# Contiguous layouts for x and the routing weights, their reload and the output matrix on the scalar queue, and a reordered step before the experts

### Which function is being tuned?

```python
def _layer(x, c, ...):
    mod = (silu(c) @ w_ada + b_ada)                 # six vectors per sequence
    h = rmsnorm(x, g_attn_norm) * (1 + sc1) + sh1
    u, q, k, v = split(h @ w_in, 4)                 # 512 columns each
    y_pool = pool_mix(u_ext, ...)                   # windowed means, small matmuls
    y_attn = attend(q, k, v)                        # block-sparse attention
    x = x + gt1 * (concat([y_pool, y_attn]) @ w_out)
    h2 = rmsnorm(x, g_ffn_norm) * (1 + sc2) + sh2
    # experts: top-1 of 4 groups, then top-2 of the 8 experts in that group
    return x + gt2 * hier_moe(h2, ...), k, v, u_ext[:, -15:]
```

### What does the change do?

- The host lays out `x`, and the routing weights, so that each partition's data is one contiguous run (16 KB, 2 KB and 2 KB), where it was many rows of 2 KB or 256 bytes.
- The reload of `x`, the routing weights, their bias and the first part of `w_out` are issued from ScalarE's queue after batch 3, `w_out` first, and no longer from SyncE's queue in the stream of keys and values. The second part of `w_out` is issued by ScalarE right after the last result of the prompt's attention is copied.
- The second half of the output product starts one point later (batch 6, "v" 0), and its steps, the squares, the sums and the norm that follow are moved over to later points of batches 6 and 7; the scaling of the prompt's tokens is done at two points instead of four.
- Behind batch 7, ScalarE runs one small Sqrt before it waits for the samples' output product; the samples' norm and routing scores come before any token is turned into rows; all ten turns stand after the last routing score, each row's store right after its two copies.

```diff
-            xT = d["xT"].rearrange("(k p) t -> p k t", p=128)
-            sp.dma_start(xP[:, :, :], xT[:, :, 0:NP]).then_inc(s["x_in"], 16)
-            sp.dma_start(xS[:, :, :], xT[:, :, NP:NT]).then_inc(s["x_in"], 16)
+            sp.dma_start(wbuf[:, :], d["xP"]).then_inc(s["x_in"], 16)
+            sp.dma_start(uxr[:, NT:NT + KT * NS], d["xS"]).then_inc(s["x_in"], 16)
...
-                    if b == 4 and c == 7:
-
-                        sp.wait_ge(s["zP"], 16)
-                        sp.wait_ge(s["ypool_out"], 4)
-                        sp.wait_ge(s["normed"], 10)
-                        sp.dma_start(xP[:, :, :], xT[:, :, 0:NP]).then_inc(s["x_back"], 16)
-                        sp.dma_start(xS[:, :, :], xT[:, :, NP:NT]).then_inc(s["x_back"], 16)
-                        sp.dma_start(wrt, d["w_route"].rearrange("(k p) n -> p k n", p=128)).then_inc(s["x_back"], 16)
-                        sp.dma_start(brt, d["b_route"]).then_inc(s["x_back"], 16)
-                        sp.dma_start(ring[:, 4 * U:5 * U], w_out[0]).then_inc(s["wo_full0"], 16)
...
-                    if b == 6 and c == 3:
-
-                        sp.wait_ge(s["p_valued"], 16)
-                        sp.dma_start(ring[:, 5 * U:6 * U], w_out[1]).then_inc(s["wo_full1"], 16)
...
-        mix_at = {(6, "q", 7): 0, (6, "v", 1): 1, (6, "v", 3): 2, (6, "v", 5): 3,
-                  (6, "v", 7): 4, (7, "q", 1): 5, (7, "q", 3): 6, (7, "q", 5): 7}
-        square2_at = {(6, "v", 0): 0, (6, "v", 2): 1, (6, "v", 4): 2, (6, "v", 6): 3,
-                      (6, "e", 0): 4, (7, "q", 2): 5, (7, "q", 4): 6, (7, "q", 6): 7}
-        sum2_at = {(6, "v", 2): 0, (6, "v", 4): 1, (6, "v", 6): 2, (6, "v", 7): 3,
-                   (7, "q", 0): 4, (7, "q", 3): 5, (7, "q", 5): 6, (7, "q", 7): 7}
+        mix_at = {(6, "v", 0): 0, (6, "v", 2): 1, (6, "v", 4): 2, (6, "v", 6): 3,
+                  (7, "q", 0): 4, (7, "q", 2): 5, (7, "q", 4): 6, (7, "q", 7): 7}
+        square2_at = {(6, "v", 1): 0, (6, "v", 3): 1, (6, "v", 5): 2, (6, "v", 7): 3,
+                      (7, "q", 1): 4, (7, "q", 3): 5, (7, "q", 5): 6, (7, "s", 0): 7}
+        sum2_at = {(6, "v", 2): 0, (6, "v", 4): 1, (6, "v", 6): 2, (7, "q", 1): 3,
+                   (7, "q", 2): 4, (7, "q", 4): 5, (7, "q", 6): 6, (7, "v", 0): 7}
...
             act.wait_ge(s["normed"], 10)
+
+            act.dma_start(ring[:, 4 * U:5 * U], d["w_out"][0]).then_inc(s["wo_full0"], 16)
+            act.dma_start(wbuf[:, :], d["xP"]).then_inc(s["x_back"], 16)
+            act.dma_start(uxr[:, NT:NT + KT * NS], d["xS"]).then_inc(s["x_back"], 16)
+            act.dma_start(uxr[:, 1536:1536 + KT * 64], d["w_route"]).then_inc(s["x_back"], 16)
+            act.dma_start(brt, d["b_route"]).then_inc(s["x_back"], 16)
             act.dma_start(o["kT"].rearrange("(j p) t -> p j t", p=128)[:, :, 0:NP], kP[:, :, :]).then_inc(s["stored"], 16)
             act.dma_start(o["v"][0:NP, :].rearrange("(r p) n -> p r n", p=128), vP[:, :, :]).then_inc(s["stored"], 16)
...
+                        if e == 15:
+
+                            act.dma_start(ring[:, 5 * U:6 * U], d["w_out"][1]).then_inc(s["wo_full1"], 16)
...
-                if (b, kind, c) == (7, "v", 1):
+                if (b, kind, c) == (7, "v", 2):
                     act.wait_ge(s["sums2"], 1)
                     act.activation(rms2[:, :], B[2][:, 0:4], ACT.Sqrt, scale=1.0 / D, bias=C["eps"]).then_inc(s["rooted2"], 1)
...
+            act.activation(rms2[:, 0:1], rms2[:, 1:2], ACT.Sqrt)
             act.wait_ge(s["mixS"], 1)
             act.activation(zoS, B[7][:, :], ACT.Copy).then_inc(s["mixS_copied"], 1)
-            act.wait_ge(s["route_parts"], 1)
-            act.activation(zr[:, 0:NP], B[6][:, :], ACT.Copy).then_inc(s["route_copied"], 1)
             act.wait_ge(s["res1S"], 2)
             act.wait_ge(s["stored"], 5 * 16)
             act.activation(sqS, xS, ACT.Square).then_inc(s["sqS_done"], 1)
+            act.wait_ge(s["route_parts"], 1)
+            act.activation(zr[:, 0:NP], B[6][:, :], ACT.Copy).then_inc(s["route_copied"], 1)
+            act.wait_ge(s["sumS_out"], 1)
+            act.activation(rS, B[2][:, NS:2 * NS], ACT.Sqrt, scale=1.0 / D, bias=C["eps"]).then_inc(s["rootS"], 1)
+            act.wait_ge(s["routeS"], 1)
+            act.activation(zr[:, NP:NT], B[7][:, 0:NS], ACT.Copy).then_inc(s["routeS_copied"], 1)
 
             def tok_out(t):
                 r = min(128, NT - 128 * (t // 2))
@@ -758,18 +755,10 @@
                 act.wait_ge(s["h2_out"], 2 * t + 2)
                 act.dma_start(h2d[256 * t:256 * t + 2 * r, :].rearrange("(p h) n -> p (h n)", h=2),
                               h2tok[0:r, t, :]).then_inc(s["h2_stored"], 16)
-            for t in range(2):
+            for t in range(10):
                 tok_out(t)
-            act.wait_ge(s["sumS_out"], 1)
-            act.activation(rS, B[2][:, NS:2 * NS], ACT.Sqrt, scale=1.0 / D, bias=C["eps"]).then_inc(s["rootS"], 1)
-            for t in range(2, 8):
-                tok_out(t)
-            act.wait_ge(s["routeS"], 1)
-            act.activation(zr[:, NP:NT], B[7][:, 0:NS], ACT.Copy).then_inc(s["routeS_copied"], 1)
-            for t in range(8, 10):
-                tok_out(t)
-            for t in range(TT):
-                tok_store(t)
+                if t % 2:
+                    tok_store(t // 2)
             act.wait_ge(s["g_exp_in"], 1)
...
-                if (b, kind, c) == (7, "v", 1):
+                if (b, kind, c) == (7, "v", 2):
                     dve.wait_ge(s["rooted2"], 1)
                     then(dve.reciprocal(rms2[:, :], rms2[:, :]))
                     dve.tensor_tensor(spread.rearrange("p (t n) -> p t n", t=4), C["ident"].unsqueeze(1).to_broadcast([128, 4, 128]),
                                       rms2[:, :].unsqueeze(2).to_broadcast([128, 4, 128]), ALU.mult).then_inc(s["rms_spread"], 1)
-                if (b, kind) == (7, "v") and 2 <= c < 6:
-                    if c == 2:
+                if (b, kind) == (7, "v") and 4 <= c < 6:
+                    if c == 4:
                         dve.wait_ge(s["rms_out"], 1)
                         dve.wait_ge(s["mixP"], 2 * KT)
-                    for k in range(2 * c - 4, 2 * c - 2):
+                    for k in range(4 * c - 16, 4 * c - 12):
                         dve.scalar_tensor_tensor(hP[:, k, :], xP[:, k, :], coef[:, k, 0:1], B[5][:, :],
                                                  ALU.mult, ALU.mult).then_inc(s["h_scaled2"], 1)
...
-                if (b, kind, c) == (7, "v", 0):
+                if (b, kind, c) == (7, "v", 1):
...
-                if (b, kind, c) == (7, "v", 2):
+                if (b, kind, c) == (7, "v", 3):
...
             def route_part(k):
                 pe.wait_ge(s["h2_ready"], k + 1)
                 return pe.matmul(B[6][64 * (k % 2):64 * (k % 2) + 64, :], wrt[:, k, :], hP[:, k, :], start=k < 2, stop=k >= KT - 2)
-            for k in range(4):
+            for k in range(2):
                 route_part(k)
             pe.wait_ge(s["mixS_copied"], 1)
             for c in range(4):
                 last = pe.transpose(B[3][:, 128 * c:128 * c + 128], zoS[:, 128 * c:128 * c + 128], C["ident"])
             last.then_inc(s["mixS_turned"], 1)
-            for k in range(4, KT):
+            for k in range(2, KT):
                 last = route_part(k)
             last.then_inc(s["route_parts"], 1)
+            pe.wait_ge(s["sumS_ready"], 1)
+            pe.matmul(B[2][:, NS:2 * NS], ones[:, :], sumS, start=True, stop=True).then_inc(s["sumS_out"], 1)
+            pe.wait_ge(s["route_copied"], 1)
+            for t in range(4):
+                last = pe.matmul(B[4][:, 36 * t:36 * t + 36], zr[:, 128 * t:128 * t + 128], halves, start=True, stop=True)
+            last.then_inc(s["route_scores"], 1)
+            pe.wait_ge(s["h2S_ready"], 1)
+            for k in range(KT):
+                h = k % 2
+                last = pe.matmul(B[7][64 * h:64 * h + 64, 0:NS], wrt[:, k, :], hS[:, k, :], start=k < 2, stop=k >= KT - 2)
+            last.then_inc(s["routeS"], 1)
+            pe.wait_ge(s["routeS_copied"], 1)
+            pe.matmul(B[4][0:NS, 144:180], zr[:, NP:NT], halves, start=True, stop=True).then_inc(s["route_scoresS"], 1)
 
...
-            for t in range(2):
-                turn_tok(t)
-            pe.wait_ge(s["sumS_ready"], 1)
-            pe.matmul(B[2][:, NS:2 * NS], ones[:, :], sumS, start=True, stop=True).then_inc(s["sumS_out"], 1)
-            pe.wait_ge(s["route_copied"], 1)
-            for t in range(4):
-                last = pe.matmul(B[4][:, 36 * t:36 * t + 36], zr[:, 128 * t:128 * t + 128], halves, start=True, stop=True)
-            last.then_inc(s["route_scores"], 1)
-            for t in range(2, 8):
-                turn_tok(t)
-            pe.wait_ge(s["h2S_ready"], 1)
-            for k in range(KT):
-                h = k % 2
```

(12 more changed lines are left out.)

### What does the profiler show before the change?

One profiled execution on the slowest core, in us unless ns is written; L12 is line 12 of the kernel. 1 busy time (PEld: TensorE's weight loads), 2 busy tenths in 40 slices (PEclk: granted clock), 3 DMA queues, 4 the chain that ended last, 5 costly groups with the idle time before them and its releaser, 6 DMA issues.

```text
span 1121.4 us, 19228 instructions
## 1 busy us (share of the span) xinstructions
PE 889.2 (79%) x7028; PEld 456.9 (41%) x7028; DVE 318.2 (28%) x717; ACT 318.3 (28%) x982; POOL 114.5 (10%) x173
## 2 busy tenths in 40 slices
PE   4679999989977878698855998777777777777773
PEld 2224535353434435252534454443434434344332
DVE  0442232272674564516353010000000000000005
ACT  3222525262555455343530111111111011110102
POOL 0000112000000000000402211111111111111110
PEclk9889999999998999899876999999999999999995
DMA  9999999998799977899771999999999999999947
GB/s 356 418 403 385 370 392 400 401 393 309 229 390 373 385 247 254 290 335 320 295 302 45 425 424 427 426 428 424 427 426 428 425 426 427 428 424 427 426 206 255
DMA packets 112387, 408.53 MB, mean 364 GB/s; under 512 B 19625, under 2 KB 24362, under 8 KB 97346
## 3 DMA queue, kind: packets, MB, share of 16 engines
q1 hardware_dynamic: 104050, 393.27, 89.1%
q0 software_dynamic: 5424, 9.46, 2.2%
q10 hardware_dynamic: 2848, 4.98, 1.2%
HBM read 400.03 MB, written 15.74 MB: 371 GB/s over the span
## 4 chain that ended last, share of the span: by engine, by line
PE 46%; DMA 36%; DVE 8%; ACT 3%; SPq 3%; issue 3%; DVEq 0%; POOLq 0%; POOL 0%; ACTq 0%
DMA ring<-in_w_up 32%; PE bank L1517 8%; PE bank L1349 8%; PE bank L1266 4%; PE bank L1258 4%; PE bank L1417 3%; PE bank L1352 3%; PE bank L1408 2%; PE bank L1286 2%; PE bank L1538 2%; DMA ring<-in_w_in 2%; PE bank L1191 2%; DVE vP L838 1%; SPq L313 1%; DVE ring L945 1%
## 5 line engine op out<-in xcount | busy, mean ns | idle before, releaser
L1517 PE MATMUL bank<-ring,big 128*64 128x256 f32 x2048 | 234.9, 383 | 72.3 <-DMA ring<-in_w_up 42.1
L1517 PEld LDWEIGHTS bank<-ring,big 128*64 128x64 f32 x2048 | 148.7, 137 | 170.8 <-DMA ring<-in_w_up 53.9
L1538 PE MATMUL bank<-ring,big 128*64 128x512 f32 x512 | 116.9, 598 | 15.2 <-ACT big L787 15.2
L785 ACT ACTIVATE big<-bank 128x256 f32<-128x256 f32 x32 | 12.3, 385 | 386.2 <-PE bank L1517 386.2
L1135 DVE TENSOR_TENSOR big<-big,bank 128x256 f32<-128x256 f32 x32 | 13.5, 421 | 302.3 <-ACT big L785 302.3
L612 ACT ACTIVATE big<-bank 128x256 f32<-128x256 f32 x128 | 47.9, 380 | 139.9 <-DVE big L870 139.7
L1266 PE MATMUL bank<-ring,big 128*16 128x128 f32 x2048 | 70.9, 281 | 0.5
L870 DVE TENSOR_TENSOR big<-bank,cst 128x512 f32<-128x512 f32 x64 | 44.0, 688 | 94.3 <-PE bank L1258 94.0
L1258 PE MATMUL bank<-ring,part 128*32 128x512 f32 x512 | 67.1, 614 | 3.7 <-ACT big L612 3.7
L630 ACT ACTIVATE big<-big,ebias 128x256 f32<-128x256 f32 x128 | 63.4, 500 | 15.9 <-DVE ebias L895 15.9
L1538 PEld LDWEIGHTS bank<-ring,big 128*64 128x64 f32 x512 | 34.0, 136 | 77.5 <-issue 54.7
(11 more groups left out here) (289 smaller groups left out, 969.3 us busy)
## 6 DMA issues: line engine op xcount, KB each, us to landing
ring<-in_kT SPq DMA_DIRECT2D x256, 256.0 KB, 7.6
ring<-in_v SPq DMA_DIRECT2D x256, 256.0 KB, 7.8
ring<-in_w_gate SPq DMA_DIRECT2D x32, 2048.0 KB, 27.3
ring<-in_w_up SPq DMA_DIRECT2D x32, 2048.0 KB, 27.4
ring<-in_w_down SPq DMA_DIRECT2D x32, 2048.0 KB, 27.2
ring<-in_w_ada SPq DMA_DIRECT2D x12, 2048.0 KB, 13.9
ring<-in_w_in SPq DMA_DIRECT2D x4, 2048.0 KB, 24.3
wbuf<-in_w_in SPq DMA_DIRECT2D x3, 2048.0 KB, 12.1
```

The lines of the kernel that those rows point to most:

```text
L1517: last = pe.matmul(B[1 + w][64 * f:64 * f + 64, 0:256], xv[:, c, h, :], wv[:, k, 256 * f:256 * f + 256], start=k == 0, stop=k == KT - 1)
L1538: last = pe.matmul(B[4 + p][64 * h:64 * h + 64, :], av[:, c, f, :], wv[:, k, 512 * h:512 * h + 512], start=k == 0, stop=k == FF // 128 - 1)
```

### What were the times without the change?

| | before |
|---|---|
| median time | 1124.23 us |
| profiled execution | 1123.21 us, span 1121.4 us |
| busy: PE / DVE / ACT / POOL | 79% / 28% / 28% / 10% |
| DMA moved | 408.53 MB, mean 364 GB/s |
| chain that ended last | PE 46%, DMA 36%, DVE 8% |
| its largest part | DMA ring<-in_w_up, 32% |
| PE idle before L1408 that ended with `w_out` | 5.6 us, once |

### What did the forecast say?

It took batches 4 to 7 as a chain of PE, DVE and ACT steps where transfer waits count fully, ahead of the expert stage's weight stream. 2 + 5.6 + 6 + 2.5 = 16 us gave 1108 us, range 1102 to 1116.

### Faster or slower?

Change in run time: -1.0%.

| | before | changed |
|---|---|---|
| median time | 1125.49 us (4 executions, 1123.22 to 1128.24) | 1114.78 us (4 executions, 1109.87 to 1117.91) |
| ratio, 95% interval | | 0.990 [0.9854, 0.9945] |
| profiled execution, span | 1123.21 us, 1121.4 us | 1117.91 us, 1115.4 us |

What follows compares the result with a forecast made beforehand.

Steps and rivals of the forecast that it cites:

- The start: First x load, which ends the chain after 10.48 us: contiguous runs save about 1.5 to 2 us, counted as 2.
- The reload: Batch 4: with w_out first on another queue, PE's 5.6 us wait for it goes, counted as 5.6 us.
- a way to no gain at all: New queue shares bandwidth with values, w_out lands late, moved norm burdens batch 7: 1126 us; same 0.04, slower 0.02.
- The second part of w_out: PE's 7.57 us idle before its use: issued about 5 us earlier, needed one point later, 1.5 us left; 6 us.
- The choice: Behind batch 7: turns and table load leave the samples' chain, 3.5 us; ranking matmul held back 1 us; net 2.5.

### Why was the prediction right in sign and range, and half again too high?

The forecast was 16 us, to 1108 (1102 to 1116), as the sum of four terms; measured were 10.7 us, to 1114.8, 1.2 us inside the upper end of the range. That it lies inside is in part luck: a term of 5.6 us gained nothing and a cost of about 4 us was left out, and two other terms came out higher than forecast, by 1.5 and 3.3 us.

**Main cause of the gain.** Two parts carry it. With only the second part of `w_out` issued early from ScalarE and its products one point later, the kernel took 1118.4 us against 1126.0, 7.5 us less. With only the samples' chain first and the token rows under the expert choice, it took 1119.6 against 1125.4, 5.8 us less. The contiguous layout alone gave 0.8 us, which the interval does not part from zero. These add up to 14.1 us, and the changed kernel with only the reload put back on SyncE's queue took 1111.05, 14.9 less than before. The changed kernel itself took 1115.4 beside it: placing the reload on ScalarE's queue costs about 4 us of what the rest wins.

**The start, forecast 2 us: the way was right, the size 1.4 us.** The load of x left the chain. The first keys of batch 4 were issued at 300.0 us on average of five profiled executions with contiguous runs and at 301.4 in three without. The two groups touch (299.3 to 301.1 and 301.0 to 302.1 us).

**The reload, forecast 5.6 us: this step failed.** The forecast took PE's wait of 5.6 us for the first part of `w_out` as time to be won, as it counted every wait for a transfer in batches 4 to 7 in full, by the low rates of the DMA engines in most of them. Where the reload lies they were fully busy in the kernel before (370 GB/s from 318 to 340 us, 393 from 340 to 360). With the reload on SyncE, `w_out` first, that wait was gone and the stage around it (batches 4, 5 and the keys of 6) still took 151.9 us where it had taken 152.0. PE was 6.2 us ahead at the product, 1.4 of it from the start. The rest went in two ways, and no wait of PE for a transfer was among them. Under the wait, DVE had run the block choice of the sample, on which the next matmuls depend; without it PE waits 2.56 us for ScalarE's exponentials, and the lead falls by 1.1 us. Two stretches at half clock behind short idle times (1.81 and 1.79 us for a group that takes 1.07, granted clock 0.66), where the kernel before ran at the full clock, took 2.0 and 1.6 us more. Why the clock fell is open. The second stretch does not come from the missing wait: behind the same 2.16 us of idle time the clock also fell with the layout alone, where PE still waited 4.68 us for `w_out`, and stayed full in all three kernels with the old layout.

**The new queue, forecast as free.** The forecast priced the issues on ScalarE at nothing. They held it for 7 us, 4.09 us in one store that had taken 0.53, and PE waited 6.05 us for ScalarE's reduction of scores. By the Trainium skill, DMA: Bandwidth & Descriptors, section Issuing engines are not separate DMA queues, a second issuing engine saves only the time of the issue, as all share the same 16 DMA engines. The trace agrees that no bandwidth was won: from 318 to 340 us the DMA engines moved 406 GB/s with the reload on ScalarE and 413 with it on SyncE. The same section calls the time of an issue "usually small relative to the DMA itself"; here seven issues took 7.0 us of an engine on the path. Moving the two stores away cut the hold to 2.3 us and won 0.6 us only, within the spread: PE then waited 3.30 us for keys, in a stretch whose DMA engines are fully busy. So the place can cost by two ways, the hold and the turn that the keys lose; the runs do not part their shares. Nor does every execution pay it: the stage with the reload took 152.5 us in one profiled execution of the changed kernel and 157.0 in the other, where the granted clock from 340 to 360 us was 0.85 and not 1.00, against 151.9 with the reload on SyncE. The 4 us rest on the medians. The forecast had named a way to no gain at all: shared bandwidth and a slow batch 7. The first was there, the second no trace shows, and that end did not come.

**The second part of w_out, forecast 6 us: 7.5 us measured alone, and mostly by another way.** The forecast saw PE idle 7.57 us for a transfer that was issued 9.8 us before its use, and expected about 1.5 us of it to be left. But 5.7 us were left, now for ScalarE's exponentials, which had been computed under the old wait. Two things made up for it. At this place the product runs at the full clock behind the sample's value matmuls (3.84 us) and no longer at half clock in front of them (6.44 us): the same work is done 14.3 us after the start of the last score group, where it took 17.0, 2.7 us less. And in batch 7 one of the eight products moved behind the last keys, under a wait for ScalarE's exponentials, which fell from 6.7 us in all three profiled kernels with the old points to 2.75 in all five executions with the new ones, about 3.9 us. The forecast had no term for that. At the first matmul behind batch 7's keys PE had won 6.1 us in all since that score group. The order of work alone would have hidden the transfer, by an estimate from these traces: issued as in the kernel before, 1.2 us ahead of that score group (468.46 us), and landing 9.7 us later, it would have been there at about 477.0 us, 2.1 before its use. No run has the order or the early issue alone.

**The choice, forecast 2.5 us: 3.7 to 4.3 us in the traces.** The sizes of the parts were right: the table load of 1.28 us is off the path, and the scores reach DVE 2.2 us behind the start of the last operation on hS instead of 4.6. (The Trainium skill, ScalarE: Activation LUTs, section What ACT_TABLE_LOAD costs, states about 1283 ns for the load itself, and the trace agrees with its 1.28 us.) The forecast took off 1 us for the ranking matmul, held back by turns and stores. That did not happen: it began at 575.67 us, 0.1 us after the last sum of counts (574.46 + 1.10), as in the kernel before. With the turns just before them the ranking matmuls ran at granted clock 1.00 and no longer at 0.50, and DVE waited 1.10 us for them instead of 1.85. The expert stage behind it did not change (508.0 to 509.1 us in all kernels), so all of this reached the end.

### What carries over to other kernels?

An engine's wait for a transfer is worth only what is left after the next chain that ran under it: before counting it, look at what the other engines did in that time and when they released the next step. A DMA issue is work of the engine that issues it, and in a stretch with busy DMA engines one took 4 us here; put a burst of issues on an engine that has slack at that moment, not on one that feeds PE. Where a product waits for its weights, look first for independent work to put in front of it, and for a wait on another engine under which a product can run: here most of what the second part of `w_out` gained came from these two, and not from loading it earlier.

### What did the runs show of the hardware?

- One DMA issue on ScalarE took 4.09 and 3.85 us as the seventh in a row, in stretches with 422 and 417 GB/s, and 0.53 us as the second. On SyncE a reload of 64 tokens in runs of 256 bytes took 6.55 us to issue in batch 4, and 0.33 or 0.51 us in contiguous runs; the same DMA in runs of 256 bytes took 0.58 us at the start of the kernel. So the short runs alone did not make the issue long.
- Issuing a transfer 15.2 us earlier made PE's use of it only 3.2 us earlier, with keys and x queued in front of it.
- Behind an idle time of 2.16 us, at the same place in the work, PE ran on at the full clock in the three profiled kernels with the old layout and at half clock in the five executions with the new one. Executions of the changed kernel spread over 9.7 us (1109.87 to 1119.54 in ten).
